# The transposed inverse in a blocked triangular inversion: transposed anew at each level, or updated by products of its own

**Profiler page.** One profiled execution on the slowest core, in us unless ns is written; L12 is line 12 of the kernel. 1 busy time (PEld: TensorE's weight loads), 2 busy tenths in 40 slices (PEclk: granted clock), 3 DMA queues, 4 the chain that ended last, 5 costly groups with the idle time before them and its releaser, 6 DMA issues.

```text
span 2441.5 us, 31287 instructions
## 1 busy us (share of the span) xinstructions
PE 2235.0 (92%) x10330; PEld 1758.7 (72%) x10330; DVE 1227.9 (50%) x1916; ACT 997.0 (41%) x1631; POOL 796.5 (33%) x352
## 2 busy tenths in 40 slices
PE   3799999898799999959979999999999989999997
PEld 2677777676578888838847888888766657888886
DVE  6366776754443332269974333325576665333322
ACT  4433444434354442265544444222455544344321
POOL 2522222221444444420013444444310003444442
PEclk8999999998899999969989999999999989999998
DMA  3211011102222222201102222322100001222321
GB/s 124 95 35 43 35 43 34 43 29 74 80 69 94 97 104 98 92 29 54 52 18 87 100 97 94 124 95 77 60 18 9 17 9 70 98 99 94 103 103 70
DMA packets 43625, 168.81 MB, mean 69 GB/s; under 512 B 4848, under 2 KB 4912, under 8 KB 43056
## 3 DMA queue, kind: packets, MB, share of 16 engines
q1 hardware_dynamic: 43056, 163.82, 19.3%
q10 hardware_dynamic: 512, 4.24, 0.4%
HBM read 165.95 MB, written 2.10 MB: 69 GB/s over the span
## 4 chain that ended last, share of the span: by engine, by line
PE 76%; DVE 12%; issue 6%; ACT 4%; POOL 1%; DVEq 1%; DMA 1%; ACTq 0%; POOLq 0%; SPq 0%
PE bank L282 20%; PE bank L284 20%; PE bank L283 20%; PE bank L1760 2%; PE bank L699 2%; DVE act L779 1%; DVE ACC L382 1%; PE bank L712 1%; DVE U L909 1%; ACT Pr L1810 1%; POOL WL L247 1%; PE bank L1724 1%; PE bank L1742 1%; PE bank L1281 1%; PE bank L1282 1%
## 5 line engine op out<-in xcount | busy, mean ns | idle before, releaser
L247 POOL TENSOR_TENSOR WL<-raw,WR 128x1024 fp32r<-128x1024 f32 (+2 forms) x274 | 705.6, 2575 | 1001.0 <-ACT WR L243 996.3
L282 PE MATMUL bank<-XR,WR 128*128 128x512 f32 x1528 | 630.0, 412 | 52.5 <-DVE XL L403 31.8
L284 PE MATMUL bank<-XR,WL 128*128 128x512 f32 x1528 | 603.4, 395 | 0.0
L283 PE MATMUL bank<-XL,WR 128*128 128x512 f32 x1528 | 602.5, 394 | 0.0
L243 ACT ACTIVATE WR<-raw 128x1024 fp32r<-128x1024 f32 (+2 forms) x230 | 256.2, 1114 | 732.4 <-PE bank L284 724.9
L282 PEld LDWEIGHTS bank<-XR,WR 128*128 128x128 f32 x1528 | 291.3, 191 | 129.8 <-issue 35.9
L282 PE MATMUL bank<-MR,WR 128*128 128x512 f32 (+1 forms) x856 | 337.4, 394 | 16.6 <-DVE ML L1446 7.8
L284 PEld LDWEIGHTS bank<-XR,WL 128*128 128x128 f32 x1528 | 291.2, 191 | 62.5
L283 PEld LDWEIGHTS bank<-XL,WR 128*128 128x128 f32 x1528 | 292.3, 191 | 59.7 <-issue 6.5
L283 PE MATMUL bank<-ML,WR 128*128 128x512 f32 (+1 forms) x856 | 333.3, 389 | 0.0
L284 PE MATMUL bank<-MR,WL 128*128 128x512 f32 (+1 forms) x856 | 332.7, 389 | 0.0
(11 more groups left out here) (289 smaller groups left out, 2760.1 us busy)
## 6 DMA issues: line engine op xcount, KB each, us to landing
raw<-w SPq DMA_DIRECT2D x224, 512.0 KB, 3.2
raw<-w SPq DMA_DIRECT2D x48, 704.0 KB, 4.0
raw<-w SPq DMA_DIRECT2D x16, 384.0 KB, 3.0
hT<-xT SPq DMA_DIRECT2D x1, 2048.0 KB, 7.7
hT<-xT ACTq DMA_DIRECT2D x1, 2048.0 KB, 7.8
out<-Y SPq DMA_DIRECT2D x8, 256.0 KB, 2.0
memT<-memT ACTq DMA_DIRECT2D x1, 1024.0 KB, 8.0
phi<-phi ACTq DMA_DIRECT2D x1, 1024.0 KB, 6.5
```

What stands on the lines that cost most here:

```text
L247: nc.gpsimd.tensor_tensor(WL[:, here], raw[:, here], WR[:, here].bitcast(F32), ALU.subtract).then_inc(weight_split, 1)
L282: nc.tensor.matmul(into, wr, xr(k0 + k), start=start, stop=False)
L283: nc.tensor.matmul(into, wr, xl(k0 + k), start=False, stop=False)
L284: mm = nc.tensor.matmul(into, wl, xr(k0 + k), start=False, stop=stop)
```

**Timings so far.**

- time, median of 3 runs: 2437.02 us (2436.64 to 2443.26)
- the profiled execution, its own time: 2443.26 us
- its span in the profile: 2441.5 us
- PE busy in the span: 2235.0 us (92%)
- DVE busy: 1227.9 us (50%)
- ACT busy: 997.0 us (41%)
- POOL busy: 796.5 us (33%)
- mean granted TensorE clock, whole span: 0.962
- stretch of the eight heads, 120 to 545 us: PE / DVE / ACT / POOL busy: 389.48 / 286.39 / 169.41 / 108.16 us
- granted clock in that stretch: 1.00

**Task.**

```python
def gated_delta_rule(q, k, v, a, b, a_log, dt_bias):
    ...
    kk = jnp.einsum("bhnid,bhnjd->bhnij", kc, kc)
    lower = jnp.where(strict, bc[..., :, None] * kk * decay, 0.0)
    rhs = jnp.concatenate([vc * bc[..., None], kc * (bc * jnp.exp(G))[..., None]], axis=-1)
    sol = lax.linalg.triangular_solve(lower + jnp.eye(CHUNK, dtype=f32), rhs, left_side=True,
                                      lower=True, unit_diagonal=True)
    u, w = sol[..., :GDN_DV], sol[..., GDN_DV:]
    ...
```

**Modification.** Levels 1 to 5 no longer transpose U. Instead, at levels 0 to 4, TensorE forms the four products As^T x T into bank 6 right behind T x As, and VectorE subtracts bank 6 from T right behind the subtraction from U. The chunks of projections between the steps are placed anew: one behind A and two behind the products of As, where it was two and one (one and one at level 5, with one more behind the levels). There are 18 chunks in the six levels before and after. On VectorE both convolution steps of a level now come behind T and the output of the last head, and the next `low` tile behind T.

```diff
@@ head_tensor @@
                 mm.then_inc(s_["A_done"], 1)
-                if lv:
-                    for b in range(NB):
-                        here = slice(b * P, (b + 1) * P)
-                        mm = nc.tensor.transpose(bank[6][:, here], g_["U"][:, here], ident)
-                    mm.then_inc(s_["T_done"], 1)
-                gap(2 if lv < LEVELS - 2 else 1)
+                gap(1)
                 pe.wait_ge(s_["A_ready"], h * 6 + (lv + 1))
                 if lv:
                     pe.wait_ge(s_["T_moved"], h * 5 + lv)
@@
                     mm = nc.tensor.matmul(bank[5][:, here], g_["T"][:, here], g_["As"][:, here], start=True, stop=True)
                 mm.then_inc(s_["U_done"], 1)
-                gap(1)
-            gap(1)
+                if lv < LEVELS - 2:
+                    for b in range(NB):
+                        here = slice(b * P, (b + 1) * P)
+                        mm = nc.tensor.matmul(bank[6][:, here], g_["As"][:, here], g_["T"][:, here], start=True, stop=True)
+                    mm.then_inc(s_["T_done"], 1)
+                gap(2)
             pe.wait_ge(s_["pT_ready"], h + 1)
@@ head_vector @@
                 V.tensor_tensor(g_["U"][:, :], g_["U"][:, :], bank[5][:, :], ALU.subtract).then_inc(s_["U_moved"], 1)
+                if lv < LEVELS - 2:
+                    dve.wait_ge(s_["T_done"], h * 5 + (lv + 1))
+                    V.tensor_tensor(g_["T"][:, :], g_["T"][:, :], bank[6][:, :], ALU.subtract).then_inc(s_["T_moved"], 1)
                 if lv < LEVELS - 3:
                     low = g_["low_a"] if lv % 2 == 0 else g_["low_b"]
                     V.tensor_tensor(blocks(low[:, :]), blocks(m), over_blocks(const(LEVEL0 + lv + 3)), ALU.mult).then_inc(s_["low_ready"], 1)
-                conv(lv // 2, 1)
-                if lv < LEVELS - 2:
-                    dve.wait_ge(s_["T_done"], h * 5 + (lv + 1))
-                    V.tensor_copy(g_["T"][:, :], bank[6][:, :]).then_inc(s_["T_moved"], 1)
                 if lv == 0 and not first:
                     output_vector(dve, order, h)
                 if lv == 2 and not first:
                     output_low_vector(dve, h)
-                conv(lv // 2, 1)
+                conv(lv // 2, 2)
```

**Outcome.** Run time went up by 0.54%.

The changed kernel took 2449.82 us (median of 6 runs, 2445.51 to 2459.28) against 2436.74 us before: a ratio of 1.0054, 95% interval 1.0034 to 1.0076. It is slower by about 13 us.

A forecast was written before the change was run, and what follows sets the result against it. The prediction took TensorE to bound the stretch of the eight heads and counted its work, the stalls that go and the stalls that come: 17 - 22 + 13 = +8 us, giving 2445 us, range 2431 to 2455 us.

The forecast's parts named there:

- slower by over 0.3%: Whole kernel: the case that the changed kernel is slower than before by more than 0.3%, chance 0.49.
- Work: TensorE in the eight heads: forty transpose groups go (-20 us), forty product groups come (+35 to +39 us), +17 us.
- Stalls that go: TensorE's waits ahead of A (18 us) and ahead of T x As (6 us): -22 us of these 24.
- The copy As: Behind A, one chunk leaves TensorE waiting for ScalarE's copy, 0.25 us at each of 48 levels and a little more: +13 us.
- That VectorE adds nothing: VectorE in the heads: it keeps the same number of equal passes, so it adds no time.

**Why the prediction came out right, and which step of it did not hold.**

The forecast was 2445 us, +8 us, in a range of 2431 to 2455 us, with "slower by over 0.3%" the likeliest case. Measured were 2449.8 us and +13 us.

**The main cause of the slowdown** is that the change adds more to TensorE than the 26.2 us of waits that it takes away. The new float32 products, 35.7 us, stand for transposes of 20.4 us, 15.3 us more work. One chunk of projections behind A is shorter than ScalarE's copy of A to As: TensorE is ready 1.58 us after A starts (307.55 to 309.13) and starts T x As at 1.82 us, 15.2 us over 48 levels with what it adds to the following group. These two come to 4.3 us more than the waits returned; 5.5 us of a wait for VectorE behind the last level and 3.5 us in heads with a stretch at half clock make it up to 13.3 us.

The copy's part is shown by a run: with one chunk moved back from behind the products to behind A, and nothing else altered, the levels fell from 244.1 to 232.1 us and the kernel took 2436.0 us, 1.0019 of the kernel before, where the changed kernel has 1.0054. So is the price of the products: with them left out it took 2416.5 us, 0.9927 of before. What the transposes cost is read from the starts in the profile alone.

**How near the number was is in part luck.** Against the measured parts the work was forecast 1.7 us too high and the waits returned 4.2 us too low, while the copy was 2.2 us too low and 5.5 and 3.5 us had no term. The first two are on the other side from the rest, so that the sum misses by 5 us and not by 11.

**Work, forecast +17 us.** Measured +15.3 us. A four-block float32 group costs 0.81 us with projections behind it and 0.89 us with another such group behind it, a group of transposes 0.36 us and 0.15 us for the switch. The forecast read the 0.97 us from A to the transposes as the cost of four products and used it as its upper price; 0.15 us of it was the switch, which it had already counted with the transposes. The Trainium skill, page "TensorE: Matmul & The Clock Gate", part 4, gives about 275 ns for a transpose of 128x128 in a kernel and says that its result goes to PSUM and needs a copy by VectorE. The trace of the kernel before agrees, here with float32, with 273 ns each and a 0.69 us copy. That is the length of one; four in a row took 0.36 us from start to start.

**Stalls that go, forecast -22 us of 24.** Ahead of A, where TensorE waited for the subtraction from U, 18.1 us stood and all went. Ahead of T x As, where the copy of T was awaited, 8.1 us stood where 6 were taken. In all 26.2 us went.

**The copy As, forecast +13 us.** Measured 15.2 us: the step held, with 0.22 us a level on average where 0.25 us was forecast, and 0.10 us more in the product group behind each stall, which the forecast did not have.

**That VectorE adds nothing, since it keeps the same number of equal passes, did not hold.** The number of passes did not change, but their places did. At the last level a convolution step holds up the last subtraction from U. It is lengthened to 2.63 us while GpSimd's 2.43 us pass runs, and that pass now ends 1.95 us after T x As starts, where it was 1.20 us. Both times GpSimd's work is released by the last projection ahead of A. From there TensorE now comes to T x As 0.75 us sooner: A stalls no more, and the way from A to T x As took 1.93 us in this head, where it was 2.35 us with the transposes. The waits for that subtraction rose from 0.5 to 6.3 us, the stall by 5.5 us. With that step moved behind the subtraction they were gone, but the waits for the next VectorE result rose from 7.7 to 12.0 us.

**Outside the levels** the forecast had nothing. In the profiled execution three heads are 1.2 us longer, each with a stretch at half clock (1.2 GHz; granted 0.63 over 217 to 221 us), 3.5 us in all. Each begins behind two waits for VectorE close together, 0.9 us for the last subtraction and 1.1 us for the next result, of which the kernel before has only the second and no such stretch. With the convolution step moved, the first wait was gone, the second 1.6 to 1.7 us long, and two stretches stood behind it. So the added waiting for VectorE goes with these stretches; that it causes them is not shown, and why only three of the heads with both waits have one is open. Later stages differ more by such stretches than by the change: from the end of the heads the same instructions took 1891.1 us before and 1880.2 us after.

**That the chunks' new places were the useful part of the change,** spoiled by the products alone, is refuted too: with the transposes kept and only the chunks moved the kernel took 2440.8 us, 1.0031 of before. The wait ahead of A fell from 27.7 to 4.8 us and the wait ahead of T x As rose from 13.3 to 34.6 us.

**What to carry to other kernels.**

Where fill work is spread over a chain of handovers, price each handover (the other engine's start, its pass, the way back) against the fill behind it: here the way from A to T x As needs 1.8 us and the way from T x As to the next A 1.9 us. Before, 1.6 us of work and fill stood on the second way, and it stalled; after, 1.58 us stood on the first, and that one stalled. Moving one piece moved the stall. Independent products in place of a transpose save a wait, not work: count both in the same unit, start to start. And when a change keeps the passes of an in-order engine but moves them, look at what stands ahead of the pass that the critical engine waits for.

**What the runs showed of the hardware.**

Transposes of float32 blocks were much cheaper in a row than float32 products: both show about 275 ns for one instruction, but four transposes took 0.36 us from start to start and four products, two instructions each, 0.81 to 0.89 us.

In these rows GpSimd's tensor pass lengthens VectorE's passes only in one form. With GpSimd's pass running from 310.59 to 312.98 us, after, the subtractions that read PSUM kept 0.69 us and the pass with both inputs in SBUF ended 0.55 us after GpSimd's:

```profile
310.56 0.69 DVE L908 TENSOR_TENSOR U<-U,bank 128x512 f32<-128x512 f32 x1 [1.34 <-PE bank L707]
310.59 2.39 POOL L247 TENSOR_TENSOR WL<-raw,WR 128x1024 fp32r<-128x1024 f32 x1
...
311.45 0.69 DVE L911 TENSOR_TENSOR T<-T,bank 128x512 f32<-128x512 f32 x1 [0.21 <-PE bank L712]
...
312.05 1.48 DVE L914 TENSOR_TENSOR low_a<-lower,table 128x512 f32<-128x512 f32 x1
```

The Trainium skill, page "GPSIMD Engine Reference", section 1, names the SBUF interface as shared with VectorE, with contention for, among others, VectorE instructions that have two SBUF inputs. The rows agree: 1.48 us here, against 0.68 us for the same pass at 301.88 us, with no pass of GpSimd beside it.
